# The first six FFN up weights of a layer loaded from other points of the last mixer tile

### What does this kernel compute?

```python
for l in range(DEPTH):
    h = rms_norm(x, norm1[l])
    z = h @ w_in[l]
    x_pool, q, k, v, u_s, v_s, gates = jnp.split(z, splits, axis=-1)
    y_a = pool_mixer(x_pool, w_pool[l], pool_scale[l]) @ w_proj_a[l]
    ...                       # qk norm, rotary, then
    y_b = swa_attention(q, k, v, sinks[l]) @ w_proj_b[l]
    y_c = spatial_gating(u_s, v_s, w_s[l], b_s[l], sgu_v_norm[l]) @ w_proj_c[l]
    merged = g[:, :, 0] * y_a + g[:, :, 1] * y_b + g[:, :, 2] * y_c
    x = x + merged @ w_out[l]
    h = rms_norm(x, norm2[l])
    up = causal_dwconv(h @ w_up[l], conv_w[l], conv_b[l])
    gate, val = jnp.split(up, 2, axis=-1)
    x = x + (jax.nn.silu(gate) * val) @ w_down[l]
```

### Which lines change?

After the last power_qk of a layer's last tile, and before its power_v, GpSimd now waits until the layer's key/value and query projections are all done (t_kv, t_q) and issues the loads of up weights 0 to 3. Up weights 4 and 5 stay behind power_v, with the waits for t_x, t_u and t_q, but no longer with the wait for the x that the FFN's first norm loads (d_xn). The other loads are as before.

```diff
@@ -2432,6 +2432,11 @@
         for tau in range(2, NMT):
             for o in tile_jobs(l, tau):
                 power_qk(l, o)
+            if tau == NMT - 1:
+                p.wait_ge(m.t_kv, J0[l] + NJOB[l])
+                p.wait_ge(m.t_q, Q0[l] + NJOB[l] - 1)
+                for j in range(4):
+                    load_up(l, j)
             power_v(l, tau)
         T, F = NMT * l + NMT - 1, NFT * l + NFT - 1
 
@@ -2439,10 +2444,7 @@
         p.wait_ge(m.t_x, T + 1)
         p.wait_ge(m.t_u, 2 * T + 2)
         p.wait_ge(m.t_q, Q0[l] + NJOB[l] - 1)
-        n = n_ffn(l, 0)
-        for part in range(3):
-            p.wait_ge(m.d_xn[n % 2][part], 16 * sum(1 for q in range(n + 1) if q % 11 and q % 2 == n % 2))
-        for j in range(6):
+        for j in range(4, 6):
             load_up(l, j)
         for c in range(8):
             p.wait_ge(m.t_y, 24 * T + 3 * c + 3)
```

### Where does the old version spend its time?

How to read it: one execution, slowest core, us unless ns; L and a number is a source line. 1 busy time by engine, 2 the same in 40 slices (tenths; PEclk the granted TensorE clock), 3 DMA queues, 4 the chain that set the end, 5 groups by cost and what they waited for, 6 DMA issues and landing times.

```text
span 1856.1 us, 37221 instructions; the slowest of 8 cores (1848.8 to 1856.1 us)
## 1 busy us (share of the span) xinstructions
PE 1815.5 (98%) x11693; PEld 1050.8 (57%) x11728; DVE 1388.3 (75%) x2624; ACT 896.6 (48%) x1544; POOL 178.0 (10%) x167
## 2 busy tenths in 40 slices
PE   6999999999999999999999999999999899999999
PEld 4665555556555555555555755555575455555555
DVE  5877786776896959595977777867669496969594
ACT  3564454454453636262644644544446163636362
POOL 4211001112100000000113110010130000000000
PEclk9999999999999999999999999999999999999999
DMA  9973323219994040403966333233399812121202
GB/s 188 174 144 70 92 60 90 79 17 205 189 182 110 1 117 1 116 1 102 169 131 110 80 78 89 64 73 86 64 192 190 161 56 55 56 55 55 56 19 60
DMA packets 134605, 178.06 MB, mean 96 GB/s; under 512 B 37264, under 2 KB 104080, under 8 KB 134416
## 3 DMA queue, kind: packets, MB, share of 16 engines
q1 hardware_dynamic: 101120, 111.30, 22.5%
q0 software_dynamic: 32000, 63.68, 22.3%
q10 hardware_dynamic: 1296, 0.69, 0.1%
HBM read 197.88 MB, written 34.64 MB: 125 GB/s over the span
## 4 chain that ended last, share of the span: by engine, by line
PE 94%; DMA 3%; issue 1%; DVE 1%; ACT 1%; DVEq 0%; POOL 0%; ACTq 0%; SPq 0%; POOLq 0%
PE ps L693 34%; PE ps L644 18%; PE ps L706 16%; PE ps L678 6%; PE ps L662 6%; PE ps L512 3%; PE ps L499 3%; PE ps L526 2%; PE ps L630 2%; DMA Wq<-wq 1%; PE ps L550 1%; PE ps L564 1%; DMA out<-xf 1%; DMA xf<-x 0%; DMA xA<-xw 0%
## 5 line engine op out<-in xcount | busy, mean ns | idle before, releaser
L693 PE MATMUL ps<-hF,Wup 128*128 128x438 bf16 (+3 forms) x3520 | 638.2, 342 | 0.0
L1892 DVE SCALAR_TENSOR_TENSOR acc<-ps,vecs_s,acc 128x436 f32<-128x436 f32 (+3 forms) x880 | 526.5, 649 | 31.4 <-ACT acc L1332 28.7
L1332 ACT ACTIVATE acc<-ps,vecs_s 128x436 f32<-128x436 f32 (+3 forms) x440 | 308.0, 702 | 436.7 <-PE ps L693 434.8
L693 PEld LDWEIGHTS ps<-hF,Wup 128*128 128x128 bf16 x3520 | 341.4, 97 | 293.5
L644 PE MATMUL ps<-hM,Wgp 128*128 128x384 bf16 (+3 forms) x2304 | 388.9, 313 | 1.2 <-ACT th L1322 1.2
L706 PE MATMUL ps<-gT,Wdn 128*128 128x436 bf16 (+3 forms) x1760 | 321.3, 343 | 5.9 <-DVE xf L1910 5.9
L644 PEld LDWEIGHTS ps<-hM,Wgp 128*128 128x128 bf16 x2304 | 223.3, 98 | 121.4 <-issue 2.8
L706 PEld LDWEIGHTS ps<-gT,Wdn 128*128 128x128 bf16 x1760 | 170.6, 97 | 151.5 <-issue 9.5
L1860 DVE SCALAR_TENSOR_TENSOR th<-th,ps 128x384 f32<-128x384 f32 (+3 forms) x288 | 148.8, 518 | 114.0 <-PE ps L662 102.7
L1322 ACT ACTIVATE th<-ps 128x384 f32<-128x384 f32 (+3 forms) x288 | 131.1, 463 | 170.7 <-PE ps L644 127.0
L1910 DVE TENSOR_TENSOR xf<-ps,xf 128x436 f32<-128x436 f32 (+3 forms) x80 | 47.6, 596 | 164.2 <-PE ps L706 134.8
(11 more groups left out here) (154 smaller groups left out, 1507.3 us busy)
## 6 DMA issues: line engine op xcount, KB each, us to landing
Wup<-wup POOLq DMA_DIRECT2D x44, 512.0 KB, 32.5
Wgp<-wgp POOLq DMA_DIRECT2D x16, 1024.0 KB, 28.5
x<-xr SPq DMA_DIRECT2D x72, 192.0 KB, 2.8
Wdn<-wdn POOLq DMA_DIRECT2D x16, 704.0 KB, 68.4
xr<-xw SPq DMA_DIRECT2D x40, 192.0 KB, 5.4
xf<-x SPq DMA_DIRECT2D x32, 218.0 KB, 3.0
x<-xf SPq DMA_DIRECT2D x32, 218.0 KB, 2.8
xf<-x SPq DMA_DIRECT2D x32, 205.0 KB, 4.2
```

The source lines that it names most:

```text
L693: i = t.matmul(ps[:, b, 0:w], lhsT=m.Wup[j][:, gv, kc, :], rhs=m.hF[:, kc, 0:w], start=(kc == 0), stop=(kc == 7))
L1332: a.activation(out=m.acc[:, v % 3, gv, 0:w], in_=ps[:, (2 * v + gv) % 5, 2:2 + w], func=AF.Identity, scale=m.vecs[:, l, 62 + ch * 3 + 2:62 ...
L1892: v.scalar_tensor_tensor(out=acc, in0=ps[:, (2 * q + gv) % 5, k:k + w], scalar=m.vecs[:, l, 62 + ch * 3 + k:62 + ch * 3 + k + 1], in1=acc, ...
```

### How fast was the old version?

| what | value |
|---|---|
| time, median of 3 (lowest to highest) | 1852.33 us (1851.24 to 1852.49) |
| profiled execution, its own time | 1857.16 us |
| span of its slowest core (core 2) | 1856.1 us |
| span of its fastest core (core 7) | 1848.8 us |
| mean granted TensorE clock, core 2 / core 7 | 0.996 / 1.000 |
| busy on core 2: TensorE / VectorE / ScalarE / GpSimd | 98% / 75% / 48% / 10% |
| up weights, 44 loads of 512 KB, median from issue to landing | 32.5 us |
| down weights, 16 loads of 704 KB, median | 68.4 us |

### What happened to the run time?

Change in run time: +0.44%.

The kernel became slower: 1860.74 us against 1852.2 us before (medians of six executions each, measured together); ratio 1.0044, 95% interval 1.0033 to 1.0055. By the medians that is +8.5 us. The forecast was 1848.6 us. In some executions (one of the six of the changed kernel, 1981 us) the cores of one die or of both run longer at a lower granted clock, and every ratio, and every time given with the experiments, leaves those out.

The account below looks back on a forecast made before the run. TensorE was taken to bound the kernel, with a removable xf wait in layer 1's DMA backlog. Core 7's 1848.8 us less its 1.3 us wait, plus 1.1 us beyond the span, gave 1848.6 us, between 1845.8 and 1852.6.

Parts of the forecast that it names:

- the reload of an xf buffer: Layer 1, first FFN tile: store 10.07 us and reload 9.23 us in the DMA backlog; the wait should go on every core.
- The size, 0.2%: Whole kernel: predicted gain of 3.7 us or 0.2% against the timed 1852.3 us.
- the fastest core's span without its wait: Floor of the forecast: core 7's span 1848.8 us less its 1.3 us wait, 1847.5 us.
- the collision: Layer 1: early loads meet the queries' and keys' transposing transfer, issued at 1305.09, needed at 1313.95; slower at 0.10.
- all ways to a slower kernel: Whole kernel: chance that the change makes it slower, 0.10.
- some microseconds: Scores' wait in a layer if the transposing transfer landed past 1314, with a lower clock behind it.
- meets no wait and gives nothing: Layer 0: the same move of loads was said to meet no wait and gain nothing.
- the bad case: TensorE waits for the delayed transposing transfer in a layer, lower clock follows, little won behind: 1857 us; slower at 0.10.

### Why was the prediction wrong?

**The cause of the result.** Moving four up-weight loads (2 MB) to the last query projection put them on the DMA engines just before the transposing transfer of the last block's queries and keys. That transfer then took 12.1 to 14.8 us in layer 1 instead of 3.2 to 4.2, and the scores, which have about 9 us of other matmuls to hide it, waited 3.4 to 6.1 us by core. Behind the wait TensorE ran some matmuls at 1.2 GHz, so that the part of layer 1 from tile 3's output projection to tile 4's was 5.3 to 9.0 us longer than the 67.7-67.8 us before; in layer 0 the same wait (0.3 to 2.0 us) lost another 0.6 to 4.0 us. With the same loads held back only until that transfer had landed, the transfer took 3.2 to 4.6 us, that part was back at 67.7-67.8 us, and the kernel ran at 0.9975 (0.9965 to 0.9986) of the time before instead of 1.0044 (1.0033 to 1.0055). That one wait, and nothing else, separates the two kernels.

**Right: what bounded the kernel and what could be won.** The prediction saw TensorE waiting in layer 1 for the reload of an xf buffer, 1.3 to 5.9 us by core, in a DMA backlog that the late start of the up loads made, and said that the earlier loads would end it on every core. They did: the first FFN tile of layer 1 took 92.2-92.3 us on all cores, against 93.8-100.7 before. The size, 0.2%, was about right too, as the kernel with the loads held back shows (-0.25%, interval -0.35 to -0.14). The level was not: the forecast took the fastest core's span without its wait, 1847.5 us, for the slowest core's. With the loads held back, with all six behind the last tile's power_v and with two early instead of four, the slowest cores had spans of 1851.1, 1848.6 and 1850.5 us, the first and the last on cores that were already late at 350 us.

**Wrong: the collision was put at nothing in the sum.** This is the step that failed. The forecast of 1848.6 us is the span without any wait plus 1.1 us; it holds no term for the transposing transfer that the early loads meet. The prediction named that meeting as the strongest way to a slower kernel, with the right transfer, but gave all ways to a slower kernel 0.10. It cost 5.3 to 9.0 us in layer 1 alone. The trace of before held the size. The xf store took 10.07 us in the backlog; the median of such stores is 2.8 us in layer 0 and 3.3 in layer 1, so a backlog makes one 3.0 to 3.6 times as long. An estimate from these, made after the result: applied to the 3.9 us of the transposing transfer on core 2 that is 12 to 14 us, a landing at 1317 to 1319 for scores due at 1313.95, a wait of 3 to 5 us. The prediction stopped at "some microseconds", and then weighed it as unlikely.

**Wrong: layer 0 "meets no wait and gives nothing".** On core 2 before, the transfer is issued there at 392.6 us and the scores come at 404.84, 12.2 us of room. With a latency of 12.3 to 14.0 us that was not enough: TensorE waited 0.3 to 2.0 us by core, and on the two cores with the longest waits (1.6 and 2.0 us) the part from layer 0's first key/value projection for tile 5 to tile 4's output projection grew by 3.7 and 4.0 us: only there did the granted clock fall behind the wait (to 0.50 and 0.54 in a stretch of 2 us). Two cores that waited 1.5 us stayed at 1.00 and lost 1.9 and 2.0 us. The prediction looked at layer 0's FFN only, not at what the moved loads would meet there. On core 0 that was even two transposing transfers: the attention result's, issued at 388.5 us, took 11.8 us, and that of the queries and keys was issued at 394.1, before it had landed.

**Too small: the time of the bad case, 1857 against 1860.7 us.** It counted the wait in one layer and little of the clock. On one core the wait of 5.1 us cost 7.2, and one of 2.0 us cost 4.0: after each TensorE worked at 1.2 GHz for a few microseconds (behind the longer one eight gate matmuls in 2.54 us, at a granted clock of 0.50, then 1.30 again, at 1.00). The Trainium skill, "TensorE: Matmul & The Clock Gate", section "What's actually happening", has an idle array fall to 1.2 GHz and rise after renewed activity; the trace agrees, with those two times. It also took little to be won behind the wait, whereas the first FFN tile of layer 1 became 1.5 to 8.4 us shorter on every core; without that the loss would have been larger still.

**The sum as it came out.** On core 0, the slowest of the changed kernel: the span of 1854.4 us before, less the 6.0 of the first FFN tile, plus 4.0 us in layer 0 and 7.2 in layer 1, plus 0.3 in the other stretches, is 1859.9, and with the 1.1 us by which an execution exceeds its span 1861.0; the profiled execution took 1860.97. The timed runs show the slowest core, and cores differ in how long the transfer is held, so the worst core's loss counts and not the mean one.

**Why the transfer is held so long** was not isolated by an experiment, but the trace narrows it. Core 0 of the changed kernel, all DMA traffic from 1306 to 1330 us (queue, kind: packets, MB, share of 16 engines; then issues with the median us to landing):

```profile
q0 software_dynamic: 1088, 2.10, 54.9%
q1 hardware_dynamic: 1216, 0.30, 9.8%
...
Wup<-wup POOLq DMA_DIRECT2D x4, 512.0 KB, 11.2
qk<-qkn SPq DMA_TRANSPOSE x1, 13.8
attnT<-attn_tm SPq DMA_TRANSPOSE x1, 8.0
```

The up loads moved 2.10 MB in 1088 packets, 1.9 KB each; the two transposing transfers 0.30 MB in 1216 packets, 0.25 KB each. The same view in stretches of 2 us shows who got the engines: 1310 to 1312, right behind the issue of the queries' and keys' transfer, and then 1316 to 1318 and 1318 to 1320 us.

```profile
q0 software_dynamic: 181, 0.37, 109.4%
...
q0 software_dynamic: 183, 0.34, 90.4%
q1 hardware_dynamic: 183, 0.05, 17.1%
...
q0 software_dynamic: 191, 0.36, 94.5%
q1 hardware_dynamic: 192, 0.05, 17.9%
```

In the first line, which has no second queue beside it, only the loads moved. From 1316 us on the two queues moved equal numbers of packets, 183 against 183 and 191 against 192, and cores 3 and 5 show the same (187 against 188 and 190 against 191 from 1316 to 1318). With packets of 0.25 KB against 1.9 the transfer so gets about an eighth of the bytes. When the loads' packets ran out, 655 packets of the transposing transfers went in the last 2 us; in the kernel before, with no load beside it, 670 packets went in 2 us on the same core. The transfer landed at 1323.9 us, when the slowest of the four loads (15.2 us from an issue between 1306.3 and 1308.5) was just done. The Trainium skill, "DMA: Bandwidth & Descriptors", section "Queues, rings and completion order", states that each engine goes round its queues one packet at a time; the trace agrees from 1316 us on, with those equal counts. In the first 6 us after its issue the transfer got far less: no packet in 4 us and 44 in the next 2, against 454 of the loads, and why stays open.

### What carries over to other kernels?

Before a bulk load is moved into a quiet stretch, list every small transfer that a busy engine waits for there, in every layer, with issue time, latency and the time of its reader. Then take as its latency the time that the bytes queued ahead of it need. Here, an estimate from the trace's rate in a backlog (167 to 173 GB/s): 2.1 MB need about 12 us and 1.05 MB about 6 us; measured were 12.1 to 14.8 us behind four loads and 3.7 to 9.2 behind two. Multiplying the latency by what a backlog does to another transfer finds the wait of layer 1, but in layer 0 gives 2.6 x 3.6 = 9.4 us, inside the room of 12.2, where 12.3 to 14.0 were measured. If the time does not fit the room, start the load behind that transfer's landing: here one wait on its semaphore turned +0.44% into -0.25%. A wait that looks superfluous, like the late start of the loads here, may be what keeps a quiet stretch quiet; and taking less of the move (all six loads only some 10 us earlier) already removed the whole backlog wait and left the transfer at 3.2 to 3.4 us, though by time alone that kernel was not told from the one before (0.9991, 0.9965 to 1.0017).

### What did the runs show of the hardware?

A transposing transfer of 160 KB inside SBUF took 3.7 us on an otherwise idle stretch and 13.8 us on the same core with 2 MB of weight loads issued 1.6 to 3.8 us ahead of it, while the whole 2.4 MB of that stretch took 65% of the DMA engines' time over 24 us. Side by side the two moved packet for packet, 183 of 0.25 KB against 183 of 1.9 KB in 2 us. That it is the small packets that make it lose, and not that it transposes, is likely but not shown: no plain transfer of small packets met the loads at that point.

A wait of TensorE of 5.1 us cost 7.2 us in all: behind it the granted clock was 0.50 until 1328 us, and eight gate matmuls took 2.54 us instead of 1.30.
